# Router logits from un-normalised rows, with the second tile in halves, on one Trainium2 core

**Profile.** One profiled execution on the slowest core, in us unless ns is written; L12 is line 12 of the kernel. 1 busy time (PEld: TensorE's weight loads), 2 busy tenths in 40 slices (PEclk: granted clock), 3 DMA queues, 4 the chain that ended last, 5 costly groups with the idle time before them and its releaser, 6 DMA issues.

```text
span 1344.6 us, 18996 instructions
## 1 busy us (share of the span) xinstructions
PE 1132.5 (84%) x6216; PEld 458.1 (34%) x6217; DVE 318.2 (24%) x726; ACT 194.0 (14%) x361; POOL 16.3 (1%) x45
## 2 busy tenths in 40 slices
PE   4999999999799999999877776767787787777895
PEld 1887676774233333333211111111221221112231
DVE  1135221242322113222112211211112212111134
ACT  1122221101111111111111111111111111111112
POOL 3000000000000000000000000000000000000000
PEclk9999999999699999999988878887988898889898
DMA  9996444536299999699999999999999999999993
GB/s 344 294 381 200 157 156 157 184 123 214 109 368 417 418 417 374 250 386 418 418 417 417 417 418 418 418 418 418 418 417 417 417 418 418 418 417 418 417 382 142
DMA packets 108208, 464.89 MB, mean 346 GB/s; under 512 B 15700, under 2 KB 35288, under 8 KB 72344
## 3 DMA queue, kind: packets, MB, share of 16 engines
q1 hardware_dynamic: 107128, 462.49, 86.9%
q0 software_dynamic: 576, 1.26, 0.4%
q10 hardware_dynamic: 480, 0.79, 0.2%
HBM read 463.47 MB, written 1.05 MB: 345 GB/s over the span
## 4 chain that ended last, share of the span: by engine, by line
PE 49%; DMA 26%; SPq 20%; issue 2%; DVE 2%; ACT 1%; DVEq 0%; ACTq 0%
DMA stage<-in_exp_w_dram 24%; SPq L510 19%; PE SC L1126 9%; PE PJ L687 9%; PE PJ L1197 7%; PE PJ L1098 3%; PE PJ L693 3%; PE PJ L945 2%; PE SC L1135 2%; DMA stage<-in_ada_w_dram 2%; PE PT L1143 2%; PE OB L1143 1%; PE OB L743 1%; PE SC L863 1%; PE PJ L1106 1%
## 5 line engine op out<-in xcount | busy, mean ns | idle before, releaser
L1126 PE MATMUL SC<-stage 128*32 128x512 f32 (+1 forms) x2240 | 417.9, 701 | 160.2 <-DMA stage<-in_exp_w_dram 121.1
L1126 PEld LDWEIGHTS SC<-stage 128*32 128x32 f32 (+1 forms) x2240 | 96.2, 126 | 472.8 <-DMA stage<-in_exp_w_dram 302.1
L1197 PE MATMUL PJ<-stage 128*32 128x512 f32 (+1 forms) x1120 | 169.8, 596 | 0.8 <-DMA stage<-in_exp_w_dram 0.8
L1836 DVE TENSOR_SCALAR stage<-SC 128x512 f32<-128x512 f32 x35 | 24.2, 692 | 524.1 <-PE SC L1126 524.1
L687 PE MATMUL PJ<-nT,stage 128*128 128x256 f32 x512 | 116.0, 386 | 2.2 <-DVE nT L1537 2.2
L687 PEld LDWEIGHTS PJ<-nT,stage 128*128 128x128 f32 x512 | 97.3, 192 | 24.0 <-issue 11.0
L1440 ACT ACTIVATE stage<-stage 128x512 f32<-128x512 f32 x35 | 22.0, 630 | 485.3 <-DVE stage L1836 485.3
L1197 PEld LDWEIGHTS PJ<-stage 128*32 128x32 f32 (+1 forms) x1120 | 47.6, 119 | 120.6 <-issue 113.0
L1098 PE MATMUL PJ<-ntok,stage 128*64 128x512 f32 x288 | 77.9, 664 | 4.3 <-DVE stage L1795 4.3
L1445 ACT ACTIVATE stage<-PJ 128x512 f32<-128x512 f32 x35 | 20.9, 597 | 230.1 <-PE PJ L1197 230.1
L1795 DVE TENSOR_SCALAR stage<-stage 128x64 f32 x72 | 15.0, 251 | 164.0 <-issue 164.0
(11 more groups left out here) (324 smaller groups left out, 738.4 us busy)
## 6 DMA issues: line engine op xcount, KB each, us to landing
stage<-in_exp_w_dram SPq DMA_DIRECT2D x384, 1024.0 KB, 20.7
stage<-in_ada_w_dram SPq DMA_DIRECT2D x24, 1024.0 KB, 10.3
stage<-in_w_in_dram SPq DMA_DIRECT2D x19, 1024.0 KB, 9.6
stage<-in_w_out_dram SPq DMA_DIRECT2D x4, 1024.0 KB, 4.8
stage<-in_w_in_dram SPq DMA_DIRECT2D x8, 256.0 KB, 5.2
stage<-in_w_up_nsa_dram SPq DMA_DIRECT2D x1, 2048.0 KB, 7.8
stage<-in_w_up_ml_dram SPq DMA_DIRECT2D x1, 2048.0 KB, 7.7
xres<-in_x_dram SPq DMA_DIRECT2D x1, 1024.0 KB, 16.0
```

Source lines behind the costliest of these rows:

```text
L1126: last = mm(out_, lhs[:, 0:n], quarter(rows, q), tile_position=(0, col), skip_group_check=True, **flags)
L1197: last = mm(XB[r0:r0 + n, :], lhs, weights(ch, (k % 2) * D + half * HD, (k % 2) * D + (half + 1) * HD), start=first, stop=final, tile_posi ...
L1836: ts_(two(glu), HH[:, :, 0:HD // 2], LIMIT, None, ALU.min).then_inc(glu_min, 1)
```

**Starting point.**

| what | us |
|---|---|
| median of three runs | 1346.53 (1345.15 to 1348.01) |
| the profiled execution, its own time | 1346.62 |
| its span in the trace | 1344.6 |
| last product of the output projection begins its last part (L968) | 322.21 |
| one-row work for the tables on VectorE, first to last (L1768 to L1787) | 345.38 to 347.81 |
| first product with expert weights begins (L1126) | 356.84 |
| TensorE busy in the span | 1132.5 (84%) |
| DMA traffic | 464.89 MB, mean 346 GB/s |

**Reference program.**

```python
h += (1 + gate1(c)) * mix                      # 256 tokens x 1024
n  = rms_norm(h, g2) * (1 + scale2(c)) + shift2(c)
logits = n @ w_router + b_router               # 32 experts
top_v, top_i = lax.top_k(logits, 4)
gate = softmax(top_v)
# each expert (1024 -> 2 x 1024 -> 1024) works on the rows of n that chose it
h += (1 + gate2(c)) * sum over a token's four experts of gate * expert(n)
out = rms_norm(h, final_g)
```

**Change tried.** The second norm's transposes take the rows of the residual stream `xres` itself, half a tile at a time. Their evacuation multiplies by the column scale alone. The shift's share of the logits is a product of its own (`shift_logits`) and is added to the router's bias; the root is applied to the 128 x 32 logits. The normalised rows `ntok`, which the gather reads, are written by ScalarE after the exponentials of the router. The second tile's output projection is done half by half of its columns instead of by pairs of weight rows. The rows of the second gate move behind the router in the list. The one-hot rows of the first block are written before the tables, from block 0 of the ramp; for the later blocks the row of the ramp is the block's number modulo four (not shown). `memb`, `lower` and `ones` are BF16.

```diff
...
-    sched += [("mix", i) for i in range(KD // 2)] + [("mix_tile", 1, 0), ("second_norm", 0), ("mix_tile", 1, 1)]
-    sched += [("logits", 0), ("gate_rows", 1), ("second_norm", 1), ("logits", 1), ("router",)]
+    sched += [("mix", i) for i in range(KD // 2)] + [("mix_half", 0), ("second_norm", 0), ("mix_half", 1)]
+    sched += [("logits", 0), ("second_norm", 1), ("logits", 1), ("router",), ("gate_rows", 1)]
...
         fold = sb("fold", [P, 32])
-        ones = sb("ones", [P, P])
-        lower = sb("lower", [P, P])
+        ones = sb("ones", [P, P], BF16)
+        lower = sb("lower", [P, P], BF16)
         modrow = sb("modrow", [P, 3, 512])
...
-                    pe.wait_ge(h_done, 1)
+                    pe.wait_ge(h_done, 2)
                     for half in range(2):
...
                     last.then_inc(mix_tile0, 1)
-                if s == 1:
-                    last.then_inc(mix_chunk, 1)
+            def mix_half(half):
+                for k in range(KD):
+                    w = ring[:, loads[("mix", k // 2)][0], :].rearrange("p (k n) -> p k n", n=D)
+                    last = mm(PJ[half][:, :], merged[:, k, P:2 * P], w[:, k % 2, half * HD:(half + 1) * HD],
+                              start=(k == 0), stop=(k == KD - 1), skip_group_check=True)
+                    if half and k % 2:
+                        last.then_inc(mix_chunk, 1)
+                if half == 0:
+                    last.then_inc(mix_tile0, 1)
...
-                pe.wait_ge(ntok_done, 2 + s)
-                pe.wait_ge(ntok_act, 1 + s)
+                for half in range(2):
+                    pe.wait_ge(h_done, 2 * s + half + 1)
+                    if s:
+                        pe.wait_ge(n_scaled[half], 2)
+                    for k in range(4 * half, 4 * half + 4):
+                        last = tr(SC[half][:, (k % 4) * P:(k % 4 + 1) * P], xres[:, s, k * P:(k + 1) * P], ident[:, :])
+                    last.then_inc(h_turned, 1)
+            def shift_logits():
                 pe.wait_ge(cols_done, 2)
-                if s:
-                    for n_ in range(2):
-                        pe.wait_ge(n_scaled[n_], 2)
                 for k in range(KD):
-                    last = tr(SC[k // 4][:, (k % 4) * P:(k % 4 + 1) * P], ntok[:, s, k * P:(k + 1) * P], ident[:, :])
-                last.then_inc(h_turned, 1)
+                    last = mm(PT[1][:, T:T + NE], bcol[:, 1, k:k + 1].to_broadcast([P, P]), wr[:, k, :], start=(k == 0), stop=(k == KD - 1),
+                              skip_group_check=True)
+                last.then_inc(shift_turned, 1)
...
                 last.then_inc(logitsT_psum, 1)
+                if s == 0:
+                    shift_logits()
                 pe.wait_ge(logitsT_copied, s + 1)
...
                     mix(item[1], 0)
-                elif kind == "mix_tile":
-                    for i in range(2 * item[2], 2 * item[2] + 2):
-                        mix(i, 1)
+                elif kind == "mix_half":
+                    mix_half(item[1])
                 elif kind == "second_norm":
...
             pe.wait_ge(gatesT_done, 1)
+            pe.wait_ge(ntok_act, 1)
             gather(1, first=True)
...
                     s = item[1]
-                    act.wait_ge(h_done, s + 1)
+                    act.wait_ge(cols_done, 2)
+                    act.wait_ge(h_turned, 2 * s + 1)
+                    for k in range(4):
+                        last = A(nT[:, k, s * P:(s + 1) * P], SC[0][:, k * P:(k + 1) * P], ACT.Copy,
+                                 scale=scol[:, 1, k:k + 1])
+                    last.then_inc(n_scaled[0], 1)
+                    act.wait_ge(h_done, 2 * s + 2)
                     A(sqs, xres[:, s, :], ACT.Square, accum_out=ssq[:, s:s + 1]).then_inc(ssq_done[1], 1)
...
-                    act.wait_ge(rstd_done, s + 1)
-                    A(ntok[:, s, HD:], xres[:, s, HD:], ACT.Copy, scale=rstd[:, s:s + 1]).then_inc(ntok_act, 1)
-                    act.wait_ge(h_turned, s + 1)
-                    for k in range(4):
-                        last = A(nT[:, k, s * P:(s + 1) * P], SC[0][:, k * P:(k + 1) * P], ACT.Identity,
-                                 bias=bcol[:, 1, k:k + 1], scale=scol[:, 1, k:k + 1])
-                    last.then_inc(n_scaled[0], 1)
                 elif kind == "logits":
...
                     last.then_inc(top_exp, 1)
+                    act.wait_ge(rstd_done, 2)
+                    for s in range(TT):
+                        last = A(ntok[:, s, :], xres[:, s, :], ACT.Copy, scale=rstd[:, s:s + 1])
+                    last.then_inc(ntok_act, 1)
                     act.wait_ge(gatesT_psum, 1)
...
-                    if s == 0:
-                        dve.wait_ge(mix_tile0, 1)
-                    else:
-                        dve.wait_ge(mix_chunk, KD // 2)
                     for half in range(2):
-                        ins = tt_(ntok[:, s, half * HD:(half + 1) * HD], (OB, PJ)[s][half][:, :],
-                                  rg1[:, half * HD:(half + 1) * HD], ALU.mult)
-                    link(ins)
-                    tt_(xres[:, s, :], xres[:, s, :], ntok[:, s, :], ALU.add).then_inc(h_done, 1)
+                        if s == 0:
+                            dve.wait_ge(mix_tile0, 1)
+                        elif half == 0:
+                            dve.wait_ge(mix_tile0, 2)
+                        else:
+                            dve.wait_ge(mix_chunk, KD // 2)
+                        part = slice(half * HD, (half + 1) * HD)
+                        link(tt_(ntok[:, s, part], (OB, PJ)[s][half][:, :], rg1[:, part], ALU.mult))
+                        tt_(xres[:, s, part], xres[:, s, part], ntok[:, s, part], ALU.add).then_inc(h_done, 1)
+                    dve.wait_ge(h_turned, 2 * s + 2)
+                    tt_(nT[:, 4:KD, s * P:(s + 1) * P], SC[1].rearrange("p (k t) -> p k t", k=4),
+                        scol[:, 1, 4:KD].rearrange("p (k o) -> p k o", o=1).to_broadcast([P, 4, P]), ALU.mult
+                        ).then_inc(n_scaled[1], 1)
+                    if s:
+                        dve.wait_ge(moe_in, 16 * 6)
+                        dve.wait_ge(shift_turned, 1)
+                        tt_(rbias, rbias, PT[1][:, T:T + NE], ALU.add).then_inc(rbias_done, 1)
                     dve.wait_ge(ssq_done[1], s + 1)
...
                     dve.reciprocal(rstd[:, s:s + 1], std[:, s:s + 1]).then_inc(rstd_done, 1)
-                    dve.wait_ge(rstd_done, s + 1)
-                    ts_(ntok[:, s, 0:HD], xres[:, s, 0:HD], rstd[:, s:s + 1], None, ALU.mult).then_inc(ntok_done, 1)
-                    dve.wait_ge(h_turned, s + 1)
-                    for k in range(4, KD):
-                        ins = ts_(nT[:, k, s * P:(s + 1) * P], SC[1][:, (k - 4) * P:(k - 3) * P],
-                                  scol[:, 1, k:k + 1], bcol[:, 1, k:k + 1], ALU.mult, ALU.add)
-                    ins.then_inc(n_scaled[1], 1)
                 elif kind == "mod_cols":
...
                     link(dve.tensor_reduce(logit, PT[1][:, 0:TT * P].rearrange("p (s g e) -> p s e g", s=TT, g=4), AX, ALU.add))
-                    dve.wait_ge(moe_in, 16 * 6)
-                    link(tt_(logit, logit, rbias.rearrange("p (a e) -> p a e", a=1).to_broadcast([P, TT, NE]), ALU.add))
+                    dve.wait_ge(rbias_done, 1)
+                    dve.wait_ge(rstd_done, TT)
+                    for s in range(TT):
+                        ins = stt_(logit[:, s, :], logit[:, s, :], rstd[:, s:s + 1], rbias, ALU.mult, ALU.add)
+                    link(ins)
                     for s in range(TT):
...
                     by_expert = chosen.rearrange("p s j e -> p s e j")
-                    dve.tensor_reduce(memb, by_expert, AX, ALU.add).then_inc(memb_done, 1)
+                    dve.tensor_reduce(memb[:], by_expert, AX, ALU.max).then_inc(memb_done, 1)
                     dve.wait_ge(top_exp, 1)
...
                     rk = rank[:, :, 0:NE]
-                    link(stt_(rk, PT[0][:, 0:2 * NE].rearrange("p (s e) -> p s e", s=TT), 1.0, memb, ALU.add, ALU.mult))
+                    link(stt_(rk, PT[0][:, 0:2 * NE].rearrange("p (s e) -> p s e", s=TT), 1.0, memb[:], ALU.add, ALU.mult))
                     link(ts_(rk, rk, -1.0, None, ALU.add))
+                    for s in range(TT):
+                        ins = ts_(onehot[:, s, :], iota_f[:, 0, :], rank[:, s, 0:1], None, ALU.is_equal)
+                    ins.then_inc(hot_done, 1)
...
-            def make_hot(e_, i_, first=False):
-                hot = iota_f[:, bass.ds(i_, 1), :].rearrange("p a n -> p (a n)")
+            def make_hot(e_, b_):
+                hot = iota_f[:, bass.ds(b_, 1), :].rearrange("p a n -> p (a n)")
                 for s in range(TT):
-                    ins = ts_(onehot[:, s, :], hot, rank[:, s, bass.ds(e_, 1)], None, ALU.is_equal)
-                if first:
-                    ins.then_inc(hot_done, 1)
-                else:
```

(12 more changed lines are left out.)

**After the run.** Run time stayed within half a per cent, down by 0.48%.

The changed kernel takes 1339.64 us (median; 1338.46 to 1340.51) against 1345.92 us (1345.15 to 1348.01) for the kernel before in runs beside it: 6.3 us less, a ratio of 0.9952 with a 95% interval of 0.9939 to 0.9964. The profiled execution took 1339.8 us, its span 1337.7 us (1344.6 us before).

The account below looks back on a forecast made before the run. The prediction took a serial chain from the output projection to the first expert product, not transfers, as the bound. Gains of 3.4, 2.5 and nothing sum to 5.9 us: 1346.5 less 5.9 is 1340.6 us, range 1338.0 to 1343.6.

Parts of the forecast that it names:

- The bound: From the output projection's end to the first expert product: a serial chain; the time should fall by nearly what that product gains.
- The first stretch: From tile 1's residual sum (329.28 us) to the top-eight search (340.69): search reached at about 337.3, a gain of 3.4 us.
- the evacuation of the transposes: Between the transposes and the logits, before the search: its 1.50 us was to stay.
- The transposes themselves: Before the search: square, root and normalised rows no longer ahead of them; their 1.90 us should run nearer to full speed.
- square and root: Before the search: ScalarE now does them between the evacuation and the copy of the logits; no size of its own.
- the halves: At the output projection's end: half of the residual sum is already made while TensorE finishes; no size of its own.
- the shift's product: Before the search: TensorE has this product in its queue; no size of its own.
- The second stretch: From the search to the gather, 8.8 us: about 6.3 us, a gain of 2.5 us, as one-hot rows skip the tables' wait.
- the gate rows: Between the ranks and the gather, where they now stand: 1.13 us at full clock and about 2 at half.
- The types: Rank products before the gather: BF16 brings little, as VectorE makes the gates beside them; no size given.
- The third stretch: From the gather to the first expert product: its 7.4 us stays.
- The clock as the way to the other side: First expert product: TensorE staying at half speed adds some 14 us, time about 1354 us; slower by over 0.2%: chance 0.03.

**Why the prediction was right.**

**The main cause.** The kernel became 6.3 us faster (1345.92 to 1339.64 us) because a serial chain between the output projection and the first product with expert weights became 6.77 us shorter. By the time of that product the ring of weights is full and its transfers stand still (DMA share 0.04 and 0.02 from 350 to 360 us after the change), and the refills behind it wait until the product frees slots. Two parts made the gain. With only the un-normalised rows, the tile by halves and the later gate rows, the kernel took 1341.87 us against 1346.19, and the product came 4.17 us earlier. With only the first one-hot rows ahead of the tables it took 1342.76 us against 1346.19, and the product came 3.52 us earlier. Alone they make 7.69 us, together 6.77: from the search to the gather it took 5.24 us with only the one-hot rows and 6.18 us with everything, where the second gate's rows stand in between. Whether these rows would cost less in their old place was not tried.

**The bound.** The prediction said that the time falls by nearly what is taken from this chain. It held for the changes of up to 6.8 us: -3.5 of chain gave -3.4 us, -4.2 gave -4.3, -5.4 (all changes, with the gate rows made twice) gave -5.0, -6.5 (all changes but BF16) gave -6.9, and -6.8 gave -6.3. Each of these medians is known to some 2 us only, so it is partly luck that the forecast of 5.9 us is nearer to the median's 6.3 us than to the chain's 6.8 us. In the traces, transfers that the kernel before began at 651 and 1254 us came 6.96 and 6.92 us earlier. One wait was not in the prediction: ahead of the first product the refills also stop for the tables (12.8 us of SyncE's time after the change, 17.2 us before). It does not set the end, as with only the one-hot rows moved the tables came no sooner (their last step began 18.81 against 18.48 us after the end of the projection) and the time still fell by 3.4 us.

**The first stretch, to the search for the top eight.** The prediction gave it a gain of 3.4 us; it was 4.2 us (11.41 to 7.22 us). This term was the one that was sized too small, and most of the difference between the forecast of 5.9 us and the chain's 6.8 us lies in it. The prediction let the evacuation of the transposes stay at 1.50 us; written as a copy with a scale and without the shift's bias it took 1.14 us for the same four tiles on ScalarE. TensorE's clock has no part in that: for tile 0, where the granted clock was 1.00 in both kernels, it fell from 1.50 to 1.14 us as well. The logits of tile 1 took 0.64 us instead of 1.08 us, and the transpose of the logits 0.33 us instead of 0.47 us. TensorE's granted clock had been 0.50, its lower level, from 335 to 340 us before, after TensorE had stood idle for 2.89 us ahead of the transposes; after the change that wait is gone, and the clock was 1.00 from 330 to 335 us and 0.78 in the next 5 us. The transposes themselves took 1.04 us instead of 1.90 us, which the prediction had foreseen. It had also foreseen that square and root come between the evacuation and the copy of the logits on ScalarE: the copy began 0.65 us after the logits of tile 1 had ended (0.06 us before).

**What the prediction credited to the halves.** It counted the first half of the residual sum as made while TensorE finishes. It is made there, but this was no gain in this kernel: with tile 1 put back to pairs of weight rows, the search still came 7.31 us after the projection (7.32 with halves). The logits of tile 0 and the shift's product, 0.64 and 1.97 us, stand in TensorE's queue ahead of the transposes and cover the sum in either order. With the shift's product moved behind the transposes, the search came 1.12 us sooner: the prediction named that product as standing in the queue, and it was on the chain.

**The second stretch, to the gather.** The gain was put at 2.5 us and was 2.58 us (8.76 to 6.18 us). The gather no longer waits for the tables. What now ends the wait is TensorE's own queue: the gate rows take 2.08 us there, at about half of their former speed (1.13 us), as predicted. Made twice, they delayed the gather by 1.70 us. The types were said to bring little, as VectorE makes the gates beside the rank products; with 32-bit ranks the gather came 0.27 us later.

**The third stretch, gather to first product.** It was to stay at 7.4 us and stayed (7.39 and 7.40 us).

**The clock as the way to the other side.** The prediction feared that TensorE would stay at half speed through the first product, at a price of some 14 us. It did not: the granted clock was 0.50 from 345 to 350 us and 1.00 from 355 us, and the product took 14.62 us instead of 14.78 us. No run shows that price. An estimate from a profile in which the clock was 1.00 throughout and the product took 14.00 us is twice that less the 14.78 us, so 13.2 us. The Trainium skill, "TensorE: Matmul & The Clock Gate", section "What's actually happening", says that the engine has just the two rates of 1.2 and 2.4 GHz and that sustained work lifts it to the upper one, at a moment that varies between runs. The trace agrees as far as it goes: from 340 to 360 us the granted clock was 0.50, 0.50, 0.86 and 1.00 in four stretches of 5 us, and it rose while TensorE was busy.

**What to carry to other kernels.**

When a prefetch ring is full and its transfers stand still, the serial chain in front of the consumer is worth about its full length (shown here for 3.5 to 6.8 us), even in a kernel in which the transfers set the pace later on. Look for the stretch where the DMA share falls to nearly zero, and ask what ends it: here one such stretch ended with the tables and did not count, and the next ended with the first product and did. Scale factors per row commute with a product over columns, so a norm's root can be applied to the small result while the product already runs. Before splitting a tile to start a sum early, look at what else stands in the consumer's queue: here 2.6 us of other products hid the sum anyway. The type of the small rank products mattered by 0.27 us only, as another engine worked beside them.

**What the runs showed that was not expected.**

The clock rose at different moments in kernels that are nearly alike. From 345 to 350 us it was 0.50 in the changed kernel, and 1.00 both when tile 1 was put back to pairs of weight rows and when the shift's product was moved behind the transposes. With one profile of each kernel it stays open whether the edit or chance moved it. Busy time by stretch of the kernel with pairs (PE, PEld, DVE, ACT, POOL, then the granted clock, DMA share and GB/s):

```profile
345.00:350.00 5.00, 3.26 (x22) 1.14 (x20) 2.58 (x4) 1.88 (x2) 0.00 (x0) 1.00 0.96 401
...
365.00:370.00 5.00, 5.00 (x18) 2.75 (x16) 1.25 (x3) 0.63 (x2) 0.54 (x1) 0.85 0.96 400
370.00:375.00 5.00, 5.00 (x24) 1.37 (x24) 1.53 (x3) 0.00 (x0) 0.00 (x0) 0.81 0.27 102
```

There the gather took 2.96 us instead of 3.68 and the first product 14.00 us instead of 14.62, but the clock fell once more between 365 and 375 us, while TensorE was busy all the time. The profile with the shift's product later shows the same fall (0.85 and 0.81), and the changed kernel's does not (1.00 and 1.00). At 414 us the lead of the kernel with pairs over the changed kernel, 1.26 us at the first product, was down to 0.15 us (414.18 against 414.33).

Gains of the chain beyond 6.8 us may not reach the end in full. With the shift's product later, the chain was 8.53 us shorter than before and the median fell by 7.34 us (interval 4.8 to 9.3); with tile 1 by pairs, 7.80 and 5.27 us (3.8 to 7.8). The medians do not settle it, and the traces, one execution each, only show where a lead can go. With the shift's product later the lead over the changed kernel was 1.33 us at the last bias product of the stretch in which TensorE sets the pace, and 0.38 us at the next long transfer in the chain:

```profile
616.94 1.02 PE SC L1152 x8
...
643.76 24.70 DMA stage<-in_exp_w_dram
```

Changed kernel:

```profile
618.27 1.02 PE SC L1152 x8
...
644.14 24.65 DMA stage<-in_exp_w_dram
```

With tile 1 by pairs, a lead of 0.09 us at the first of these two points is a lag of 1.06 us at the second. From the one point to the other, where the transfers take over the pace, it took between 25.5 and 27.0 us in the eight profiles, the kernel before included. So it may be chance that took the lead; what sets that length stays open.
